# Mixture-of-experts block loop: where expert results are buffered and stored, and how gate-and-up rows are laid over the partitions

### What does this kernel compute?

```python
def expert_block(args):
    t_blk, e = args
    xb = xt[t_blk]
    g_, u_ = jnp.split(xb @ w_gu[e], 2, axis=-1)      # w_gu[e]: 1024 x 1024
    return (jax.nn.silu(g_) * u_) @ w_dn[e]           # w_dn[e]: 512 x 1024

y = y.reshape(cap, -1) * gate_buf[:, None].astype(y.dtype)
return jax.ops.segment_sum(y, tok_buf, num_segments=n_tok)
```

### Which lines change?

The result buffer `yb` becomes two buffers of 256 columns used in turn; ScalarE no longer issues the store, and GpSimd issues it inside its loop, behind the load of a later block, with a wait for the store before it. The token buffer moves, and two blocks are loaded ahead of the loop, so `xs` has one more spare block. Partition p of the gate-and-up tile holds rows 8p to 8p+7 of the matrix, 32 KB in one run of DRAM, in place of the rows p, p+128, ... of 4 KB each. The routing phase writes the token rows with their columns in the matching order.

```diff
-XROWS = (TMAX + 1) * B
+XROWS = (TMAX + 2) * B
...
-                    act.activation(rows[u // 2][:, (u % 2) * HALF:(u % 2 + 1) * HALF], bank[4 + u % 4][:], ACT.Copy).then_inc(re, 1)
+                    act.activation(rows[u // 2].rearrange("p (k h a) -> p h k a", k=KT, h=2)[:, u % 2],
+                                   bank[4 + u % 4][:].rearrange("p (a k) -> p k a", k=KT), ACT.Copy).then_inc(re, 1)
...
-        src = e_w_gu[layer].rearrange("e (k p) n -> p e k n", p=P)
+        src = e_w_gu[layer].rearrange("e (p k) n -> p e k n", p=P)
...
-        xr = region(a0, 256)
+        xr = region(a0 + 1536, 256)
...
-        yb = region(a0 + 1024, 256)
+        yb = region(a0 + 1024, 2 * 256)
...
-                def load(t):
+                for t in range(2):
+                    if t:
+                        pool.wait_ge(xt_t, t)
                     pool.dma_start(xr, quarters(xs, t)).then_inc(xl, 16)
-
-                load(0)
+                for row in range(2):
+                    pool.dma_start(tabd[row:row + 1, :], tab[0:1, :]).then_inc(yst, 16)
+                    pool.wait_ge(yst, 16 * (row + 1))
                 n = total(pool)
-                with pool.Fori(1, n + 1) as t:
-                    pool.wait_ge(xt_t, t)
-                    load(t)
-                pool.wait_ge(xl, (n + 1) * 16)
+                with pool.Fori(0, n) as t:
+                    pool.wait_ge(xt_t, t + 2)
+                    pool.dma_start(xr, quarters(xs, t + 2)).then_inc(xl, 16)
+                    pool.wait_ge(yc, t + 2)
+                    pool.wait_ge(yst, (t + 2) * 16)
+                    pool.dma_start(quarters(ys, t), yb[:, bass.ds((t % 2) * 256, 256)]).then_inc(yst, 16)
+                pool.wait_ge(xl, (n + 2) * 16)
+                pool.wait_ge(yst, (n + 2) * 16)
...
-                act.dma_start(tabd[layer:layer + 1, :], tab[0:1, :]).then_inc(yst, 16)
...
-                    act.activation(yb, bank[3][:, 0:256], ACT.Copy).then_inc(yc, 1)
-                    act.wait_ge(yc, t + 2)
-                    act.dma_start(quarters(ys, t), yb).then_inc(yst, 16)
-                act.wait_ge(yst, (n + 1) * 16)
+                    act.activation(yb[:, bass.ds((t % 2) * 256, 256)], bank[3][:, 0:256], ACT.Copy).then_inc(yc, 1)
+                act.wait_ge(yst, (n + 2) * 16)
```

More of the change, by code:

```diff
@@ L731, in _ @@
                                  bc(G[:, 0:1, :], [P, TMAX * B // P, D])).then_inc(filled, 16)
-                sp.dma_start(xs[TMAX * B:XROWS, :], G[0:B, 0, :]).then_inc(filled, 16)
+                sp.dma_start(xs[TMAX * B:XROWS, :], G[0:2 * B, 0, :]).then_inc(filled, 16)
                 sp.wait_ge(filled, 48)
```

### What does the profiler show before the change?

How to read it: one execution, slowest core, us unless ns; L and a number is a source line. 1 busy time by engine, 2 the same in 40 slices (tenths; PEclk the granted TensorE clock), 3 DMA queues, 4 the chain that set the end, 5 groups by cost and what they waited for, 6 DMA issues and landing times. The chain is left out here.

```text
span 1974.0 us, 29290 instructions
## 1 busy us (share of the span) xinstructions
PE 1254.1 (64%) x11404; PEld 785.1 (40%) x11405; DVE 548.1 (28%) x1267; ACT 373.4 (19%) x672; POOL 118.3 (6%) x142
## 2 busy tenths in 40 slices
PE   4899988865554346667775698867454654445443
PEld 2577866742222123333333576546222332222222
DVE  2777347640000000000002784385200000000001
ACT  3211124221101111111113322242111111111011
POOL 1000000001000000000002014000100000000000
PEclk8999999887877788777878799987777777777777
DMA  9574255465999999998783563514699999999994
GB/s 363 195 266 161 85 196 234 174 236 206 376 391 378 375 364 360 365 328 292 257 304 122 198 213 128 199 57 169 245 377 386 375 357 371 362 360 373 369 352 152
DMA packets 180093, 546.38 MB, mean 277 GB/s; under 512 B 17341, under 2 KB 28086, under 8 KB 180038
## 3 DMA queue, kind: packets, MB, share of 16 engines
q1 hardware_dynamic: 153538, 511.29, 70.2%
q0 software_dynamic: 15600, 23.66, 4.0%
q10 hardware_dynamic: 10900, 10.69, 1.6%
HBM read 510.62 MB, written 34.87 MB: 276 GB/s over the span
## 5 line engine op out<-in xcount | busy, mean ns | idle before, releaser
L1241 PE MATMUL bank<-arena 128*32 128x256 f32 x5184 | 390.5, 467 | 336.9 <-DMA arena<-in_e_w_gu_dram 329.1
L1241 PEld LDWEIGHTS bank<-arena 128*32 128x32 f32 x5184 | 196.7, 135 | 532.7 <-DMA arena<-in_e_w_gu_dram 332.1
L1280 DVE TENSOR_TENSOR arena<-arena,bank 128x128 f32<-128x128 f32 x81 | 23.4, 289 | 1042.0 <-ACT arena L1293 1042.0
L1252 PE MATMUL bank<-arena 128*32 128x256 f32 x2592 | 199.3, 460 | 38.8 <-DVE arena L1283 38.8
L249 PE MATMUL bank<-place_r 128*128 128x512 f32 x512 | 207.2, 405 | 14.0 <-DVE place_r L244 9.7
L250 PE MATMUL bank<-place_r 128*128 128x512 f32 x512 | 202.7, 396 | 0.0
L251 PE MATMUL bank<-place_r 128*128 128x512 f32 x512 | 202.4, 395 | 0.0
L1252 PEld LDWEIGHTS bank<-arena 128*32 128x32 f32 x2592 | 94.7, 128 | 113.1 <-issue 59.7
L1217 POOL DMA_DIRECT2D arena<-xs x83 | 56.5, 681 | 1077.4 <-PE bank L1231 997.3
L1293 ACT ACT_TABLE_LOAD x81 | 103.9, 1283 | 86.0 <-issue 86.0
L1296 ACT ACTIVATE arena<-bank 128x256 f32<-128x256 f32 x81 | 31.0, 383 | 459.6 <-DMA ys<-arena 298.1
(11 more groups left out here) (251 smaller groups left out, 1097.2 us busy)
## 6 DMA issues: line engine op xcount, KB each, us to landing
arena<-in_e_w_gu_dram SPq DMA_DIRECT2D x62, 4096.0 KB, 31.6
arena<-in_e_w_dn_dram SPq DMA_DIRECT2D x64, 2048.0 KB, 33.6
arena<-in_ada_w_dram SPq DMA_DIRECT2D x24, 2048.0 KB, 7.9
arena<-in_m_w_in_dram SPq DMA_DIRECT2D x8, 2048.0 KB, 8.4
arena<-in_d_w_in_dram SPq DMA_DIRECT2D x6, 2048.0 KB, 7.8
arena<-xs POOLq DMA_DIRECT2D x83, 128.0 KB
ys<-arena ACTq DMA_DIRECT2D x81, 128.0 KB
xs<-S SPq DMA_DIRECT2D x1, 8192.0 KB, 33.4
```

The source lines that it names most:

```text
L1241: last = pe.matmul(bank[1][32 * q:32 * q + 32, 0:256], lhs, w[:, :, q * P:(q + 1) * P], start=(k == 0), stop=(k == KT - 1), skip_group_che ...
L1252: last = pe.matmul(bank[3][32 * q:32 * q + 32, 0:256], aT[:, f * B:(f + 1) * B], dn_w[s][:, f, q * 256:(q + 1) * 256], start=(f == 0), sto ...
```

### What were the times without the change?

| | |
|---|---|
| time before, median of 3 runs | 1972.05 us (1971.93 to 1974.88) |
| profiled execution, its own time | 1975.66 us |
| profiled execution, span | 1974.0 us |
| mean granted TensorE clock | 0.827 of full speed |
| TensorE matmul busy | 1254.1 us (64%) |
| ScalarE busy | 373.4 us (19%) |
| GpSimd busy | 118.3 us (6%) |
| moved by DMA | 546.38 MB, mean 277 GB/s |
| gate-and-up loads of 4096 KB | 62, median 31.6 us from issue to landing |

### Did it help?

The kernel now needs 0.55% more time.

The kernel after took 1983.82 us (median of 5 runs, 1979.67 to 1985.73) against 1972.05 us (5 runs, 1970.92 to 1974.88): the ratio is 1.0055, 95% interval 1.004 to 1.0069. It is slower by about 12 us, clear of the noise but only 0.55%, where 1929 us had been forecast. The profiled execution of after took 1985.73 us and its span is 1984.0 us, 10.0 us more than that of before.

A forecast was written before the change was run, and what follows sets the result against it. The weight stream was taken to bound one-block experts, the single-buffered store the two-block experts late in layer 0. The sum was 1972 - 28 - 5 - 12 + 2, about 1929 us, expected between 1880 and 1970.

The forecast's parts named there:

- That the store bounds the two-block experts, and that its removal gives some 33 us: Late layer 0: evictions wait 298.1 us for the single result buffer's store; removal gives 28 us, then some 5 us.
- the 28 us: Layer 0, 850 to 1000 us: 44.3 MB at 364 GB/s would take 122 us in place of 150.
- where the stream is full, removing the wait was to give nothing: Stretches of the expert phases with full DMA engines: removing the store wait gains nothing; there the row layout decides.
- That the second buffer is what removes the wait: Evictions late in layer 0: a second result buffer removes their wait for the store before, 298.1 us in all.
- That longer pieces can only help the stream, taken as 12 us: Full weight stream, roughly 900 us: 32 KB runs, eight times fewer pieces, gain 1 to 2%, taken as 12 us.
- The rival that was named: Expert phases: late token rows cost 2 us per block over 81 blocks, near 2005 us; chance of slower 0.14.
- The second half of the rival: GpSimd's queue: its store stands ahead of the next token load; part of the rival's some 2 us a block.
- That the strided eviction in the routing phase and two table stores cost 2 us: Routing phase's strided eviction and two table stores in a row: a cost of about 2 us.

### Why was the prediction wrong?

**The main cause.** The change has a part that gains and a part that takes more than that back. With the new store alone (two result buffers, issued by GpSimd) the kernel took 1927.8 us against 1970.01 us. With the new row layout alone it took 1995.07 us against 1970.01 us. With both it takes 1983.82 us against 1972.05 us, so that on top of the new store the layout costs some 54 us (the 42.2 us gained alone and the 11.8 us lost with both). The layout is slow because each partition's 32 KB go as one piece, and with such pieces the small transfers of the other queues land late: TensorE waits 497.7 us for the token rows of its blocks. When the same layout was loaded as eight transfers of 4 KB pieces, with everything else as in the change, the wait was 92.3 us and the time 1925.25 us; with two transfers of 16 KB pieces it was 168.6 us and 1935.08 us.

**That the store bounds the two-block experts, and that its removal gives some 33 us.** Right in direction and near in size. The store part alone gained 42.2 us; the expert phase of layer 0 went from 605.5 to 569.7 us, and the stream from 850 to 1000 us from 295 to 357 GB/s, near the 364 on which the 28 us rested. It was sized too low in layer 1: where the stream is full, removing the wait was to give nothing, and 14.0 us came (545.5 to 531.5 us), with 378 GB/s from 1500 to 1800 us in place of 368. The whole profiled run gained 3.2 us less than the two expert phases together.

**That the second buffer is what removes the wait.** Wrong. Two buffers with the store still in ScalarE's queue took 1970.06 us against 1971.42 us, no gain: one store at a time was in flight, one late in layer 0 took 11.5 us, and ScalarE waited for it ahead of its next store and so ahead of the next SiLU. It is this SiLU that TensorE's next down product needs, so the down product stood still as before although the evictions hardly waited (8.6 us in all). Only the move to GpSimd's queue, where the store lands in 8.0 us and its wait no longer holds ScalarE, made the gain.

**That longer pieces can only help the stream, taken as 12 us.** This is the step that failed. The help is there and larger than the 1 to 2% foretold: the full stretch of 500 to 700 us runs at 394 in place of 378 GB/s, 4%. But the term, which was a guess with no row behind it, was a cost and not a gain: 25.1 us with the layout alone, some 54 us on top of the store part. It is paid in layer 0, whose expert phase takes 626.4 us against 569.7 us with the new store and the old layout (533.3 against 531.5 us in layer 1), and there where experts of two blocks come together: from 850 to 1000 us the kernel moves 278 GB/s, against 357 with the new store alone. From 740 to 850 us it moves 311 GB/s against 359 in the kernel before, so it loses also where the store had not been in the way. A token load issued 0.9 us behind a refill reached TensorE after 14.8 us, where one of the kernel before took 8.5 us; at 394 GB/s the 4 MB of that refill take, by an estimate, 10.6 us.

**The rival that was named.** The way to a slower kernel was that long pieces keep the DMA engines from the token loads, near 2005 us with a chance of 0.14. The first half of its mechanism is what happened, though the time came out at 1983.82 us. Its sum does not come out: 2 us for each of 81 blocks are 162 us, while 2005 lies 33 us above 1972. The price of 2 us a block was also too small for the wait itself (497.7 us over 81 blocks are 6.1 us each). Much of that wait costs nothing: where the stream is full, the wait for token rows only replaces one for weights, and layer 1 was even 12.2 us shorter than before. The second half of the rival, that GpSimd's store stands ahead of the load, weighs little: with the new store and the old layout the wait went from 65.1 to 99.4 us. With the change as it is but the store back in ScalarE's queue it was still 408.0 us.

**That the strided eviction in the routing phase and two table stores cost 2 us.** Not seen in layer 0: four such evictions take 2.04 us in both traces, and the first gate-and-up product starts at 459.12 us after and 460.91 us before. Between the two expert phases 4.2 us more pass than before (346.3 and 342.1 us), but the kernel with 16 KB pieces, which has the same evictions and table stores, takes 342.3 us there, so nothing ties this to them.

The Trainium skill, page "DMA: Bandwidth & Descriptors", section "Queues, rings and completion order", says that each DMA engine goes round its queues and changes from one to the next only at the end of a packet. By that rule a transfer in a queue of its own still waits out the pieces of the stream, longer the longer they are; the traces agree, with 92.3, 168.6 and 497.7 us of waiting for token rows at pieces of 4, 16 and 32 KB. How many pieces one turn holds, no run here shows. The same page, section "Why a DMA increments its semaphore by 16 and not by 1", has a rule by which the slowest dimension of a transfer's two sides decides how many of the 16 engines carry it, with an exception for transfers that GpSimd issues. On its DRAM side the store's slowest dimension is 4, which could be why it lands later from ScalarE's queue; no run here shows the engines of a transfer, so this stays open.

### What carries over to other kernels?

A stream of large loads can delay the small transfers that pace the blocks, although each has a queue of its own: before the pieces of the stream are made longer, look up how soon the small ones are needed, and count the 4% of rate against that. A wait that vanishes from one row can stand in another; a second buffer gives nothing while the same engine still waits for the previous store ahead of its next work. A change of two parts is priced part by part, and the interaction too, since the cost of the layout more than doubled, from 25 to some 54 us, once the store was out of the way.

### What did the runs show of the hardware that was not expected?

- The rate of a full stream of loads rose with the length of its pieces: 378, 389 and 394 GB/s at 4, 16 and 32 KB.
- A store of 128 KB under a full stream of 4 KB pieces was followed by the next one 11.5 us later from ScalarE's queue, and landed in 8.0 us from GpSimd's.
- With whole loads in 4 KB pieces SyncE was held at the issue of a load, with 32 KB pieces it hardly was. The issue of a down load took 12.0 us in the median before and 0.397 us after, as the answers for that tensor say, first before, then after (ns, min/median/max):

```profile
L1174 SPq DMA_DIRECT2D arena<-in_e_w_dn_dram x64: 368/12000/14003, 352.8 to 1911.5; - x64
```

```profile
L1175 SPq DMA_DIRECT2D arena<-in_e_w_dn_dram x64: 386/397/559, 352.3 to 1925.5; - x64
```

- TensorE's granted clock was lower with the wait at another place. From 500 to 700 us it was 0.76 of full speed before and 0.71 after, though TensorE was busy 96.36 and 98.63 us. The down product, which now comes right behind the wait for token rows, took 542 ns a matmul in the mean and not 460, and the gate-and-up product 399 ns and not 467. The down product at 918.81, behind 7.80 us of idle time, took 3.26 us at a granted clock of 0.58, near the lower of the two levels (1.2 GHz); the one at 902.96, which hardly waited, took 1.93 us at 1.00, the upper level (2.4 GHz).
